# Feed-forward up projections by seven quarter products in place of eight

### What is the reference?

```python
def sq_relu_mlp(h, w_up, w_down):          # h: 520 x 1024, w_up: 1024 x 4096, w_down: 4096 x 1024
    u = jax.nn.relu(h @ w_up)
    return (u * u) @ w_down

for i in range(DEPTH):                     # DEPTH = 2
    ...                                    # the mixer of the layer
    xp = xp + sq_relu_mlp(rms_norm(xp, norm_mlp[i]), mlp_up[i], mlp_down[i])
    xs = xs + sq_relu_mlp(rms_norm(xs, norm_mlp[i]), mlp_up[i], mlp_down[i])
```

### What was edited?

A quad is two neighbouring up blocks (256 outputs). Its weights are cut in quarters (512 inputs x 128 outputs), and so are the activations (512 inputs x 260 tokens). The quad's four output quarters are then made from seven quarter products in Winograd's form, with sums of quarters as operands, in place of eight. A quarter product is 4 x 3 = 12 products of 128x128 by 260 columns. The first two quads of each layer stay as they were (four plain blocks); the other 28 of 32 are changed.

- Sums of the activations, four per layer, are made once on GpSimd. Sums of the weights, four per quad of 512 columns, are made on VectorE; ScalarE and VectorE split the sums as they split the weights.
- In a quad TensorE makes the first product (ScalarE copies it out twice, once negated), two more into the two banks of another slot, then the seventh product *of the quad before*, and then three products that add to the banks. VectorE adds to or subtracts from the banks' contents between them.
- The relu and the square are one VectorE instruction, max(u, 0) * u, over the quad's four output quarters; before, ScalarE made the relu out of PSUM and VectorE the square.
- In a panel's end the last quad's seventh product stands between parts of the first down block, and the first two down blocks take the inputs of the last quad last.
- Buffers move: partial results go to the memory of the normed activations, weights get other homes. The panel's first pass stands outside the loop. The weights of the up projections are laid out in memory quarter by quarter. Some semaphores elsewhere are shared to free a few for this.

```diff
--- before.py
+++ after.py
+            def sums_of_tokens(layer):
+                pool.wait_ge(h_rest_ready, 16 * layer + 12)
+                slots = (T1, T1, T3, ALU.subtract), (T3, T3, T2, ALU.subtract), (T2, T2, T1, ALU.add), (T4, T4, T2, ALU.subtract)
+                for n, (out, a, b, op) in enumerate(slots):
+                    if n:
+                        pool.wait_ge(h_sums_ready, 4 * layer + n)
+                    nc.gpsimd.tensor_tensor(h_raw[:, out, :, :], h_raw[:, a, :, :], h_raw[:, b, :, :], op).then_inc(h_sums_ready, 1)
...
+                def q1_copies(i, q, start):
+                    act.wait_ge(up_product_done, product_count(layer, i, ("P1", q)))
+                    if q == start:
+                        act.wait_ge(sum_ready, DC * (2 * layer + 2))
+                    if q >= start + 2:
+                        act.wait_ge(up_added, added_count(layer, i, ("op3", q - 2)))
+                    elif start == 0 and q == 1:
+                        act.wait_ge(x_ready, i * DC + (x_before + DC))
+                    x = slot[where(("ff", layer), i, 2 * q + 1)[0]][:, 0, 0:HT]
+                    nc.scalar.activation(partial[q % 2][:, 2, :], x, ACT.Copy).then_inc(x_copied, 1)
+                    nc.scalar.activation(partial[q % 2][:, 3, :], x, ACT.Copy, scale=-1.0).then_inc(x_copied, 1)
+                def c11_relu(i, q):
+                    ps, fr = await_product(act, ("ff", layer), i, 2 * q + 1)
+                    act.wait_ge(u_rest_ready, i * 4 + (16 * layer + q))
+                    nc.scalar.activation(up_out[:, 0:HT], ps[:, 0, 0:HT], ACT.Copy).then_inc(x_copied, 1)
+                    act.wait_ge(x_copied, copied_count(layer, i, ("C11", q)))
...
+                def quad(i, q, start):
+                    q1_copies(i, q, start)
+                    if q > start:
+                        s34_high(i, q)
+                        c11_relu(i, q - 1)
+                    if q < 3:
+                        a1_high(i, q + 1, 0, KH)
+                    act.wait_ge(up_product_done, product_count(layer, i, ("P6", q)))
+                    if q < 3:
+                        s12_high(i, q + 1)
+                    else:
+                        down_high(i, 0)
+                    if q > start:
+                        await_product(act, ("ff", layer), i, 2 * q - 2)
+                    a22_high(i, q)
+                    await_product(act, ("ff", layer), i, 2 * q + 1)
+                    if q < 3:
+                        a1_high(i, q + 1, KH, DC)
+                    else:
+                        down_high(i, 1)
+                    if q > start:
+                        high_of_squares(i, q - 1)
+                def panel(i, start, last):
...
+            def s12_sums(layer, i, q):
                 base = TILE_FF1 if layer else TILE_FF0
-                s = (base + k // 4) % 2
-                done = i * BLOCKS + (PANELS * BLOCKS * layer + k + 1)
-                dve.wait_ge(w_high_ready, done)
-                nc.vector.tensor_tensor(w_part[k % 4][1][:, :, :], ring[:, s, :, 128 * (k % 4):128 * (k % 4) + 128],
-                                        w_part[k % 4][0][:, :, :].bitcast(F32), ALU.subtract).then_inc(w_rest_ready, 1)
-                if k % 4 == 3:
-                    dve.wait_ge(w_rest_ready, done)
+                raw = raw_quad(layer, q).rearrange("p (a k n) -> p a k n", a=4, k=KH)
+                if q % 2 == 0:
+                    dve.wait_ge(tile_in[(base + q // 2) % 2], i * 32 + 16 * ((base + q // 2) // 2 + 1))
+                sums = w_sums[layer]
+                nc.vector.tensor_tensor(sums[:, 0:KH, :], raw[:, 2, :, :], raw[:, 3, :, :], ALU.add).then_inc(sums_ready, 1)
+                dve.wait_ge(sums_ready, sums_count(layer, i, ("S1", q)))
+                nc.vector.tensor_tensor(sums[:, KH:DC, :], sums[:, 0:KH, :], raw[:, 0, :, :], ALU.add).then_inc(sums_ready, 1)
+            def s34_sums_of(layer, i, q):
+                raw = raw_quad(layer, q).rearrange("p (a k n) -> p a k n", a=4, k=KH)
+                sums = s34_sums[layer]
+                nc.vector.tensor_tensor(sums[:, 0:KH, :], raw[:, 0, :, :], raw[:, 2, :, :], ALU.add).then_inc(sums_ready, 1)
+                dve.wait_ge(sums_ready, sums_count(layer, i, ("S2", q)))
+                nc.vector.tensor_tensor(sums[:, KH:DC, :], w_sums[layer][:, KH:DC, :], raw[:, 1, :, :], ALU.add)\
+                    .then_inc(sums_ready, 1)
+                dve.wait_ge(sums_ready, sums_count(layer, i, ("S4", q)))
...
+                def first_addition(i, q):
+                    dve.wait_ge(up_product_done, product_count(layer, i, ("P6", q)))
+                    dve.wait_ge(x_copied, copied_count(layer, i, ("Q1 negative", q)))
+                    nc.vector.tensor_tensor(partial[q % 2][:, 0:2, :], wv_of(i, q), partial[q % 2][:, 2:4, :], ALU.add)\
+                        .then_inc(up_added, 1)
+                def c22(i, q):
+                    dve.wait_ge(up_product_done, product_count(layer, i, ("P7", q)))
+                    dve.wait_ge(up_added, added_count(layer, i, ("op1", q)))
+                    dve.wait_ge(u_rest_ready, i * 4 + (16 * layer + q))
+                    nc.vector.tensor_tensor(up_out[:, 3 * HT:4 * HT], wv_of(i, q)[:, 1, :], partial[q % 2][:, 0, :], ALU.subtract)\
+                        .then_inc(up_added, 1)
+                def c12_c21(i, q):
+                    ps, fr = await_product(dve, ("ff", layer), i, 2 * q)
+                    nc.vector.tensor_tensor(up_out[:, HT:3 * HT].rearrange("p (a t) -> p a t", a=2), wv_of(i, q),
+                                            partial[q % 2][:, 1:3, :], ALU.subtract).then_inc(up_added, 1)
+                    dve.wait_ge(up_added, added_count(layer, i, ("op3", q)))
+                    dve.sem_inc(fr, 1)
+                    dve.wait_ge(x_copied, copied_count(layer, i, ("C11", q)))
+                    nc.vector.scalar_tensor_tensor(up_out, up_out, 0.0, up_out, ALU.max, ALU.mult).then_inc(up_added, 1)
+                def quad(i, q, start):
+                    if q > start:
+                        dve.wait_ge(up_product_done, product_count(layer, i, ("P3", q - 1)))
+                        s34_sums_of(layer, i, q)
+                    if q > start + 1:
+                        u_rest(i, q - 2)
+                    if q > start:
+                        c22(i, q - 1)
+                    if q < 3:
+                        s12_sums(layer, i, q + 1)
+                    if start and q == start:
+                        u_rest(i, 1)
+                    first_addition(i, q)
+                    if q > start:
+                        s34_rest(layer, i, q)
+                    if q < 3:
+                        a1_rest(layer, i, q + 1, 0, KH, "A11")
+                    if q > start:
+                        c12_c21(i, q - 1)
+                    if q < 3:
+                        s12_rest(layer, i, q + 1)
+                    else:
+                        down_rest(layer, i, 0)
+                    a22_rest(layer, i, q)
+                    if q < 3:
+                        a1_rest(layer, i, q + 1, KH, DC, "A12")
+                    else:
+                        down_rest(layer, i, 1)
+                def panel(i, start, last):
+                    for q in range(start, 4):
+                        quad(i, q, start)
+                        if start and q == start:
+                            token_sums_rest(T4, 4, 4)
+                    u_rest(i, 2)
+                    c22(i, 3)
+                    down_rest(layer, i, 2)
+                    c12_c21(i, 3)
+                    u_rest(i, 3)
+                    down_rest(layer, i, 3)
...
+                def half_product(bank, weights, half, of_h, start, wait=None):
+                    for k in range(KH):
+                        if wait is not None:
+                            wait(k)
+                        for w, m in ((0, 0), (0, 1), (1, 0)):
+                            last = mm(bank, weights[w][:, KH * half + k, :], h_part[m][:, of_h, k, :],
+                                      start=start and k == 0 and w == 0 and m == 0, stop=k == KH - 1 and w == 1,
+                                      skip_group_check=True)
+                    return last
...
+                def fourth_product(i, q):
+                    s, _ = where(("ff", layer), i, 2 * q)
+                    pe.wait_ge(w_rest_ready, weights_count(layer, i, ("A22", q)))
+                    pe.wait_ge(up_added, added_count(layer, i, ("C22", q)))
+                    half_product(slot[s][:, 1, 0:HT], a22, 0, T4, False).then_inc(full[s], 1)
+                def quad(i, q, start):
+                    ps_wv, full_wv = claim(pe, ("ff", layer), i, 2 * q)
+                    ps_x, full_x = claim(pe, ("ff", layer), i, 2 * q + 1)
+                    x, w, v = ps_x[:, 0, 0:HT], ps_wv[:, 0, 0:HT], ps_wv[:, 1, 0:HT]
+                    first = start and q == start
```

(136 more changed lines are left out.)

358 lines of the change are left out of this document (259 added, 99 removed).

### Where does the old version spend its time?

One profiled execution on the slowest core, in us unless ns is written; L12 is line 12 of the kernel. 1 busy time (PEld: TensorE's weight loads), 2 busy tenths in 40 slices (PEclk: granted clock), 3 DMA queues, 4 the chain that ended last, 5 costly groups with the idle time before them and its releaser, 6 DMA issues.

```text
span 1854.2 us, 33492 instructions
## 1 busy us (share of the span) xinstructions
PE 1725.0 (93%) x13943; PEld 1600.6 (86%) x13951; DVE 980.3 (53%) x1510; ACT 726.6 (39%) x1235; POOL 442.8 (24%) x376
## 2 busy tenths in 40 slices
PE   7999988999999998999889897898889999999998
PEld 6989767999999997999788796676756999999997
DVE  5070457644444446376676865787523644444443
ACT  4353343332323232323455543677662332323231
POOL 4354244000000002344222221697813100000000
PEclk9999879999999999999899899799998999999999
DMA  4212122322222222241321210002293322222211
GB/s 174 91 47 92 49 97 99 131 92 92 92 91 90 90 91 99 86 143 46 114 103 46 92 58 1 1 1 79 91 375 139 137 92 92 92 91 90 90 45 46
DMA packets 26145, 170.13 MB, mean 92 GB/s; under 512 B 2154, under 2 KB 13978, under 8 KB 16234
## 3 DMA queue, kind: packets, MB, share of 16 engines
q1 hardware_dynamic: 23434, 133.31, 19.2%
q0 software_dynamic: 2592, 35.13, 5.0%
HBM read 156.26 MB, written 12.17 MB: 91 GB/s over the span
## 4 chain that ended last, share of the span: by engine, by line
PE 75%; DVE 12%; ACT 7%; issue 3%; POOL 2%; DMA 0%; ACTq 0%; SPq 0%; DVEq 0%; PEldq 0%
PE slot L2245 55%; PE slot L2501 3%; PE slot L2214 2%; ACT phase L1487 2%; PE slot L2509 2%; PE slot L2328 2%; PE slot L2479 1%; POOL phase L1007 1%; DVE xt_rest L1974 1%; PE slot L2639 1%; PE slot L2699 1%; PE slot L2610 1%; PE slot L2595 1%; DVE base L1588 1%; ACT phase L1501 1%
## 5 line engine op out<-in xcount | busy, mean ns | idle before, releaser
L1286 ACT ACTIVATE w_high<-weights 128x1024 fp32r<-128x1024 f32 x128 | 135.3, 1060 | 258.4 <-PE slot L2245 250.0
L2245 PE MATMUL slot<-h_high,w_high 128*128 128x260 f32 x1024 | 207.8, 284 | 0.0
L2245 PE MATMUL slot<-h_high,w_rest 128*128 128x260 f32 x1024 | 207.5, 284 | 0.0
L2245 PE MATMUL slot<-h_rest,w_high 128*128 128x260 f32 x1024 | 207.3, 284 | 0.0
L2245 PE MATMUL slot<-u_high,w_high 128*128 128x260 f32 x1024 | 206.3, 283 | 0.0
L2245 PE MATMUL slot<-u_rest,w_high 128*128 128x260 f32 x1024 | 206.0, 283 | 0.0
L2245 PE MATMUL slot<-u_high,w_rest 128*128 128x260 f32 x1024 | 206.0, 283 | 0.0
L1825 DVE TENSOR_TENSOR w_rest<-weights,w_high 128x1024 fp32r<-128x1024 f32 x128 | 156.0, 1221 | 31.5 <-ACT w_high L1286 31.5
L2245 PEld LDWEIGHTS slot<-h_high,w_high 128*128 128x128 f32 x1024 | 159.2, 190 | 0.3
L2245 PEld LDWEIGHTS slot<-h_high,w_rest 128*128 128x128 f32 x1024 | 159.0, 190 | 0.0
L2245 PEld LDWEIGHTS slot<-h_rest,w_high 128*128 128x128 f32 x1024 | 158.7, 189 | 0.0
(11 more groups left out here) (419 smaller groups left out, 4058.5 us busy)
## 6 DMA issues: line engine op xcount, KB each, us to landing
weights<-in_wt SPq DMA_DIRECT2D x47, 2048.0 KB, 7.8
weights<-in_state SPq DMA_DIRECT2D x2, 2048.0 KB, 8.9
out<-weights SPq DMA_DIRECT2D x2, 2048.0 KB, 8.3
weights<-in_w SPq DMA_DIRECT2D x2, 2048.0 KB, 9.3
out<-phase SPq DMA_DIRECT2D x6, 512.0 KB
x_rows<-residual SPq DMA_DIRECT2D x1, 2080.0 KB, 6.6
residual<-x_rows SPq DMA_DIRECT2D x1, 2080.0 KB, 10.9
phase<-in_x_prompt SPq DMA_DIRECT2D x2, 1024.0 KB, 6.7
```

The source lines that it names most:

```text
L1286: nc.scalar.activation(w_part[k % 4][0][:, :, :], ring[:, s, :, 128 * (k % 4):128 * (k % 4) + 128], ACT.Copy).then_inc(w_high_ready, 1)
L2245: last = mm(ps[0:w.shape[2], a, 0:HT], w[:, k, :], m[:, k, HT * a:HT * a + HT], start=k == 0 and w is high and m is x_high, stop=k == DC - ...
```

### What were the times without the change?

| | before |
|---|---|
| time, median of 3 runs | 1859.19 us (1857.99 to 1864.43) |
| span of the profiled execution | 1854.2 us |
| TensorE (PE) busy | 1725.0 us, 93% |
| VectorE (DVE) busy | 980.3 us, 53% |
| ScalarE (ACT) busy | 726.6 us, 39% |
| GpSimd (POOL) busy | 442.8 us, 24% |
| mean granted TensorE clock | 0.961 |
| chain that ended last | PE 75%, DVE 12%, ACT 7% |

### Did it help?

New time over old: 0.984, so faster.

| | before | after |
|---|---|---|
| time, median | 1859.85 us (1857.99 to 1864.43, 4 runs) | 1830.41 us (1827.19 to 1836.68, 4 runs) |
| ratio to before | | 0.984, 95% interval 0.9813 to 0.9867 |
| span of the profiled execution | 1854.2 us | 1834.8 us |
| VectorE busy | 980.3 us, 53% | 1160.0 us, 63% |

The account below looks back on a forecast made before the run. The matrix engine was taken to bound both feed-forward stages. Removed products gave 40 us, less 13 us (12 for VectorE waits, 1 for stage starts): net 27 us faster, 1832 us, between 1820 and 1852.

Parts of the forecast that it names:

- the 336 products that TensorE no longer makes: Up projections: 84 products in place of 96 in 28 of 32 quads, taking 40 us off the matrix engine.
- What VectorE gives back: Feed-forward panels: VectorE's added load makes waits of 1.5 us a panel, 12 us over eight.
- the 1 us for the start of the stages: Start of the feed-forward stages: 1 us allowed as a cost against the 40 us gain.
- The way to a slower kernel: All quads: dearer hand-overs and VectorE's 12.3 us in place of 11.45 add 24 us, 1883 us; slower by over 0.5%: 0.06.

### Why was the prediction right?

**The main cause is the 336 products that TensorE no longer makes.** The forecast put them at 28 quads x 12 products x 0.12 us = 40 us, all on the engine that sets the end. With the first product of each changed quad made twice, so that TensorE has the products of before again, and everything else of the change left in, the kernel took 1870.8 us, against 1862.5 for the kernel before in the same comparison. The panels in the loop of layer 1 went from 88.2 us on average back to 92.5, and they have 92.3 before. The panels are the cleaner reading, since the total of that run holds some 8 us that only its second layer has (below). The gain in the loop is gone, so none of it came from the moved relu, the layout or the new hand-overs.

**What VectorE gives back was sized rightly in sum.** The forecast summed VectorE's new instructions to 11.2 us in an inner quad against 10.0 of products, saw that the panel's first quad and the tail have slack, and took 1.5 us a panel, 12 us in all. The inner quads took 11.30 to 11.89 us in the trace, addition to addition. With the remainders of weights cut short, TensorE's waits in the loop vanish (88.65, 88.40 and 87.63 us a panel become 86.31, 86.32 and 86.20) under unchanged hand-overs, so the load makes the wait. The six loop panels give 11.0 us in this way, 1.8 each. With the activations' sums cut short, the stages take 706.7 us together, and with the remainders short too 694.7; the difference, 12.0 us, is VectorE's part. That it equals the forecast to the microsecond is luck: the 1.5 us a panel were set and not worked out, and with the sums short the panels gave 1.8 in the loop and 0.5 in the first.

**The term that failed is the 1 us for the start of the stages.** It missed two things that partly cancel. First, GpSimd makes the four sums of activations in 12.04 us while VectorE splits weights and squares. Two remainders took 6.74 us in place of 2.4, a square 2.71 in place of 0.70. TensorE then waited 2.6 us for weights before the first seven-product quad, and was granted a lower clock for the next microseconds (0.72 in the window after the wait; in layer 2 0.50, the lower of its two levels, 1.2 GHz). With the sums cut to 8 columns all this went, and the first panels with it from 94.07 and 95.34 to 88.94 and 88.97 us: 11.5 us. Second, the new order puts the first plain block ahead of the mean square, for which TensorE had waited 2.19 us in each layer, also with a lower clock behind it. With the old order put back (one run, on top of the short sums) the first panels grew by 3.45 and 3.44 us, so this gave 6.9 us. The start cost 11.5 - 6.9 = 4.6 us in place of 1.

**The shares of VectorE and GpSimd hang on the order in which they are cut.** With the remainders of weights cut first, the stages fall from 718.1 to 698.5 us, 19.6 us, and the activations' sums then give 3.8 more; in the order above it is 12.0 and 11.5. Both together give 23.4 us either way. The overlap lies in the first panels, where either cut shrinks the same wait of TensorE (from 2.6 us to nothing with short sums, to 1.0 with short remainders): the two panels take 189.4 us, 177.9 with short sums, 180.8 with short remainders and 177.0 with both. So the 11.5 us are the price of GpSimd's sums beside VectorE's full load, and not a price of their own.

**The sum.** -40.4 (336 products of 0.1202 us) + 12.0 (VectorE's load) + 11.5 (GpSimd's sums and the clock) - 6.9 (the order at the start) = -23.8 us, against -25.7 us measured between the marks of the two stages. Most of the other 1.9 us is in the step from product to product: a loop panel took 92.28/768 = 0.1202 us a product before and 86.31/720 = 0.1199 with both loads short. The forecast had -27. It comes this near because the price at the start that it missed is partly paid by the new order, which it missed too. The medians lie 29.4 us apart (the interval of the ratio means 25 to 35 us); what exceeds 25.7 lies outside the changed stages, whose lengths vary by some microseconds between executions, and was not traced further.

**The way to a slower kernel** needed VectorE's pace in all quads, 12.3 us each. The inner quad comes near it with up to 11.89, but the first quad of a panel passes in 8.65 us, which is the pace of the 72 products in it, and the fourth's backlog runs off under the down products, which never waited.

What stays open: in the run with the product made twice, two panels of the second layer were 4.0 and 5.8 us longer than the same code in the first layer. TensorE waited there at the loop's returns, for up to 2.14 us and with nothing in the trace that ends the waits, and 20 packets of instructions were loaded while the loop ran, against none on that queue in the first layer. That the loading makes the waits is likely but was not tested, and why it happens in one layer only is not known.

### What carries over to other kernels?

Trading products for additions pays as far as the other engine's sum per step stays under that of the products, or the excess can run off in a neighbouring stage. Add up the new instructions by step and not by stage: VectorE's 63% of the span hides inner quads at 11.3 to 11.9 us against 10.1. A short instruction that TensorE waits for should not queue behind long ones that nobody needs yet; that is read from the order in the trace, and no run here moved it. Before giving side work to GpSimd, look at what VectorE does in the same microseconds. Where two loads make one wait, cut each alone and both: either order alone would have given one of them too large a share.

### What was unexpected of the hardware?

- GpSimd's two-input additions slowed VectorE's instructions that read two operands from SBUF to about the length of a GpSimd instruction (12.04/4 = 3.0 us): 3.4 us each for the two remainders of 1.22, 2.71 for a square of 0.70. An addition of a constant out of PSUM (0.69 us) and a reciprocal (3.40 us) in the same stretch kept their times. The Trainium skill, SBUF — State Buffer, section "Who interferes with whom", says that a VectorE instruction with two SBUF inputs contends with a GpSimd instruction that reads SBUF, and that one with at most one such input does not, outside the two-port modes; the trace agrees, with the rows just given. It also calls the shared ports an exclusive lock. That fits too: the two engines' instructions end by turns, GpSimd's at 354.11, 357.48 and 360.86 us and VectorE's at 355.19, 358.56 and 361.42. GpSimd's sums took longer in turn, too: 2.45 us the first, 3.29 and 3.30 the next two.
- A wait of 2.2 to 2.6 us of TensorE in the middle of dense work could cost about as much again through the clock, and the amount differed: estimated from the products' starts, 1.6 us in layer 1 and 2.8 in layer 2 behind the same wait of 2.6. 3.2 us of waiting in six pieces of at most 0.8 us, as in the loop panels of layer 1, left the granted clock at 1.00. So did a wait of 2.14 us and one of 1.34 close behind it in the run with the product made twice, while 1.90 and 0.61 a panel later were followed by a granted clock of 0.50 (1758 to 1762 us).
- With the same loop body, instructions were loaded again at the loop's returns in one layer and not in the other (20 packets against none on the queue q8), and only the first had waits of TensorE there, of up to 2.14 us, that nothing in the trace ends.
